# Gated linear attention by tiles: row and column halves of the array in alternation, later norms, v projections in 512 columns, and an earlier copy of x

**Profiler page.** One profiled execution on the slowest core, in us unless ns is written; L12 is line 12 of the kernel. 1 busy time (PEld: TensorE's weight loads), 2 busy tenths in 40 slices (PEclk: granted clock), 3 DMA queues, 4 the chain that ended last, 5 costly groups with the idle time before them and its releaser, 6 DMA issues.

```text
span 1412.7 us, 20763 instructions
## 1 busy us (share of the span) xinstructions
PE 1374.8 (97%) x9037; PEld 1307.1 (93%) x9037; DVE 818.3 (58%) x944; ACT 529.0 (37%) x742; POOL 389.5 (28%) x299
## 2 busy tenths in 40 slices
PE   7999999999999999998999999999999999999997
PEld 6998989999999999988899877998989898999996
DVE  5256586765655556476433454648686565555655
ACT  6123252542434334334333222425254243433434
POOL 3241143333333233123001100015243332423314
PEclk9999999999999999999999999999999999999999
DMA  7322123122222212334141321321412212222232
GB/s 239 99 68 68 54 80 122 60 90 90 68 97 75 90 61 90 106 119 158 44 136 61 122 87 60 139 71 68 156 61 90 90 61 90 89 90 61 90 110 114
DMA packets 92073, 131.50 MB, mean 93 GB/s; under 512 B 2559, under 2 KB 76107, under 8 KB 91214
## 3 DMA queue, kind: packets, MB, share of 16 engines
q1 hardware_dynamic: 87328, 108.64, 23.4%
q0 software_dynamic: 3808, 19.42, 4.0%
q10 hardware_dynamic: 846, 2.11, 0.4%
HBM read 114.42 MB, written 15.74 MB: 92 GB/s over the span
## 4 chain that ended last, share of the span: by engine, by line
PE 77%; DVE 12%; ACT 4%; issue 3%; POOL 3%; DMA 1%; POOLq 0%; DVEq 0%; SPq 0%; ACTq 0%
PE ps L585 25%; PE ps L576 17%; PE ps L666 8%; PE ps L621 6%; PE ps L1126 4%; PE ps L780 4%; PE ps L835 4%; PE ps L822 3%; POOL x L2248 2%; DVE wl L1187 1%; DVE wl L1349 1%; PE ps L1099 1%; PE ps L1112 1%; DVE up L1416 1%; DVE up L1395 1%
## 5 line engine op out<-in xcount | busy, mean ns | idle before, releaser
L1187 DVE TENSOR_TENSOR wl<-stage,wh 128x2048 fp32r<-128x2048 f32 x54 | 130.9, 2424 | 81.1 <-ACT wh L1828 44.4
L2317 POOL TENSOR_TENSOR wsum<-stage 128x512 f32<-128x512 f32 x36 | 47.5, 1319 | 401.9 <-DVE wl L1349 248.3
L1819 ACT ACTIVATE wh<-stage 128x2048 fp32r<-128x2048 f32 x44 | 84.0, 1908 | 167.9 <-PE ps L576 96.9
L1349 DVE TENSOR_TENSOR wl<-wsum,wh 128x2048 fp32r<-128x2048 f32 x36 | 82.5, 2291 | 30.1 <-ACT wh L1848 29.8
L1914 ACT ACTIVATE gate<-ps 128x320 f32<-128x320 f32 x72 | 31.2, 434 | 143.0 <-PE ps L585 143.0
L1342 DVE TENSOR_TENSOR wbl<-stage,wbh 128x1024 fp32r<-128x1024 f32 x36 | 44.4, 1232 | 67.2 <-ACT wbh L1838 67.2
L576 PE MATMUL ps<-xh,wh 128*128 128x320 f32 x320 | 73.8, 312 | 3.9 <-DVE qk L1193 2.4
L576 PE MATMUL ps<-xl,wh 128*128 128x320 f32 x320 | 73.5, 311 | 0.0
L576 PE MATMUL ps<-xh,wl 128*128 128x320 f32 x320 | 73.5, 311 | 0.0
L621 PE MATMUL ps<-wh,xh 128*128 128x256 f32 x240 | 68.1, 284 | 0.0
L621 PE MATMUL ps<-wh,xl 128*128 128x256 f32 x240 | 67.9, 283 | 0.0
(11 more groups left out here) (374 smaller groups left out, 4511.3 us busy)
## 6 DMA issues: line engine op xcount, KB each, us to landing
stage<-w_ffn_gate SPq DMA_DIRECT2D x22, 1024.0 KB, 5.4
stage<-w_ffn_up SPq DMA_DIRECT2D x22, 1024.0 KB, 5.3
stage<-w_ffn_down SPq DMA_DIRECT2D x22, 1024.0 KB, 5.0
stage<-w_in_odd SPq DMA_DIRECT2D x12, 1024.0 KB, 5.4
x_spill<-x POOLq DMA_DIRECT2D x3, 2560.0 KB, 9.1
x<-x_spill SPq DMA_DIRECT2D x3, 2560.0 KB, 10.4
stage<-w_in_even SPq DMA_DIRECT2D x6, 1024.0 KB, 5.0
stage<-w_out_even SPq DMA_DIRECT2D x4, 1024.0 KB, 4.9
```

Of the source, the lines that this page charges most:

```text
L1187: dve.tensor_tensor(wl[:, s].rearrange("p k c -> p (k c)"), stage[:, s, :], f32(wh[:, s].rearrange("p k c -> p (k c)")), ALU.subtract).the ...
L1349: dve.tensor_tensor(wsl[:, u % 2, :], wsum[:].rearrange("p i c -> p (i c)"), f32(wsh[:, u % 2, :]), ALU.subtract).then_inc(w_lo, 1)
L1819: act.activation(wsh[:, u % 2, :], flat_stage(u), ACT.Copy).then_inc(w_hi, 1)
```

**Old kernel.**

| | us |
|---|---|
| median of 3 runs | 1415.53 (1415.29 to 1416.31) |
| the profiled execution's own time | 1414.55 |
| its span in the profile | 1412.7 |
| PE busy | 1374.8 (97%) |
| DVE busy | 818.3 (58%) |
| ACT busy | 529.0 (37%) |
| POOL busy | 389.5 (28%) |
| DVE in 775.6 to 897.8 us (the attention stage) | 62.65 |
| DVE updates of the state S, L1773 | 13.2 in 32 |
| DVE scaling of the normed output, L1727 | 8.6 in 20 |
| ACT copy of x at the end, L2038 | 1.0 each |

**Reference program.**

```python
# layer 0 (even): z = h @ w_in, v = layer_norm(gelu(z[..., 1024:1536]))
# layer 1 (odd), 4 heads, DK = 128, DV = 256, CHUNK = 64:
def step(s, inp):
    qi, ki, vi, bi = inp
    b_last = bi[:, :, -1:, :]
    q_dec = qi * jnp.exp(bi)
    k_inv = ki * jnp.exp(-bi)
    k_to_end = ki * jnp.exp(b_last - bi)
    att = jnp.where(mask, jnp.einsum('bhik,bhjk->bhij', q_dec, k_inv), 0.0)
    o = jnp.einsum('bhik,bhkv->bhiv', q_dec, s) + jnp.einsum('bhij,bhjv->bhiv', att, vi)
    s_new = jnp.exp(b_last[:, :, 0, :])[..., None] * s + jnp.einsum('bhjk,bhjv->bhkv', k_to_end, vi)
    return s_new, o
...
o = rms_norm(o, g_onorm.reshape(GLA_HEADS, GLA_DV)).reshape(B, L, D_V)
y = (o * jax.nn.silu(r)) @ w_out
```

**Modification.** The two chunks of a tile are taken together. Keys times values (`kvp`) are made for a pair of heads, the rows of the even and the odd chunk in alternation, each into a bank of its own. Queries times states (`o`) follow for the whole tile, the output halves in alternation. There are three state buffers, VectorE updates two states per pair of heads, and the norm is a step of its own, placed in `CORE` behind the next tile's first pair. The streams' states alternate their rows too. The v projections move 512 columns over four blocks of the width per unit, with loads cut to match. The transfer of x back waits for the last state and output. At the end x is copied ahead of the right squares for tiles 1 to 3.

```diff
-        ("kv", 0, 0), ("out", 0), ("r", 2), ("kv", 0, 1), ("out", 1), ("kv", 1, 0), ("scores", 0), ("r", 3), ("kv", 1, 1), ("r", 4),
-        ("chunk", 0), ("chunk", 1), ("scores", 1), ("r", 5), ("chunk", 2), ("turn", 0, 0), ("chunk", 3), ("turn", 0, 1), ("r", 6),
-        ("out", 2), ("kv", 2, 0), ("r", 7), ("kv", 2, 1), ("out", 3), ("kv", 3, 0), ("scores", 2), ("r", 8), ("kv", 3, 1),
-        ("turn", 1, 0), ("r", 9), ("turn", 1, 1), ("chunk", 4), ("chunk", 5), ("scores", 3), ("turn", 4, 0), ("r", 10), ("turn", 4, 1),
-        ("r", 11), ("chunk", 6), ("turn", 2, 0), ("chunk", 7), ("turn", 2, 1), ("r", 12), ("r", 13), ("turn", 3, 0),
+        ("kv", 0, 0), ("out", 0), ("r", 2), ("kv", 0, 1), ("out", 1), ("kv", 1, 0), ("scores", 0), ("r", 3), ("kv", 1, 1),
+        ("scores", 1), ("r", 4), ("kvp", 0, 0), ("r", 5), ("kvp", 0, 1), ("o", 0),
+        ("kvp", 1, 0), ("norm", 0), ("r", 6), ("kvp", 1, 1), ("turn", 0, 0), ("r", 7), ("turn", 0, 1), ("o", 1),
+        ("out", 2), ("kv", 2, 0), ("norm", 1), ("r", 8), ("kv", 2, 1), ("out", 3), ("scores", 2), ("kv", 3, 0), ("r", 9), ("kv", 3, 1),
+        ("turn", 1, 0), ("scores", 3), ("turn", 1, 1), ("kvp", 2, 0), ("r", 10), ("kvp", 2, 1), ("o", 2),
+        ("kvp", 3, 0), ("norm", 2), ("r", 11), ("kvp", 3, 1), ("turn", 4, 0), ("o", 3), ("turn", 4, 1), ("norm", 3), ("r", 12),
+        ("turn", 2, 0), ("r", 13), ("turn", 2, 1), ("turn", 3, 0),
...
-        S = at("S", o_gate, [2, HEADS, DV])
+        S = [at("S0", o_gate, [HEADS, DV]), at("S1", o_gate + 4096, [HEADS, DV]), at("S2", o_x + 16384, [HEADS, DV])]
...
+            for i in range(2):
+                load(U_V + i, a["w_in_even"][0, i * SG:(i + 1) * SG, U_V * UW:])
...
+            for j in range(4):
+                p, i = divmod(j, 2)
+                load(U_VV + j, w_in[i * SG:(i + 1) * SG, D + p * SG:D + (p + 1) * SG])
...
+            sp.wait_ge(s_done, 8)
+            sp.wait_ge(o_full, 4)
             sp.dma_start(x[:].rearrange("p k n -> p (k n)"), a["x_spill"]).then_inc(x_back, 16)
...
-                    for k in range(KB):
-                        for n, (w, mv_) in enumerate(((wh, xh), (wl, xh), (wh, xl))):
-                            last = pe.matmul(ps[:, bank[t], half * UW:(half + 1) * UW], mv_[:, k, tile(t)], w[:, u % 2, k, :],
-                                             start=(k == 0 and n == 0), stop=(k == KB - 1 and n == 2))
+                    for k in range(4):
+                        for n, (w, mv_) in enumerate(((vh, xh), (vl, xh), (vh, xl))):
+                            last = pe.matmul(ps[:, bank[t], :], mv_[:, 4 * i + k, tile(t)], w[:, k, :],
+                                             start=(i == 0 and k == 0 and n == 0), stop=(i == 1 and k == 3 and n == 2))
...
+                for odd in range(2):
+                    for q in (2 * i, 2 * i + 1):
+                        rows_ = slice(32 * q, 32 * q + 32)
+                        ins = pe.matmul(ps[:, KV_BANK + q % 2, odd * DV:(odd + 1) * DV], km[odd][rows_, tile(h)],
+                                        vv[rows_, 4, h * DV:(h + 1) * DV], start=True, stop=True)
...
+            def keys_values(t, p):
+
+                kv_free(("kvp", t, p))
+                if t == 0 and p == 0:
+                    pe.wait_ge(cleared, 3)
+                for h in (2 * p, 2 * p + 1):
+                    for odd in range(2):
+                        rows_ = slice(CHUNK * odd, CHUNK * odd + CHUNK)
+                        last = pe.matmul(ps[:, KV_BANK + odd, (h % 2) * DV:(h % 2 + 1) * DV], kend[rows_, t, tile(h)],
+                                         vv[rows_, t, h * DV:(h + 1) * DV], start=True, stop=True)
+                last.then_inc(kv_full, 1)
+
+            def frames_out(t):
+
+                pe.wait_ge(att_done, t + 2)
+                pe.wait_ge(o_normed, O_NORMED[t] - 1)
                 for h in range(HEADS):
+                    pe.matmul(span(O_BANK, D)[:, h * DV:(h + 1) * DV], att[:, t % 2, tile(h)], vv[:, t, h * DV:(h + 1) * DV],
+                              start=(h % 2 == 0), stop=False, skip_group_check=True)
+                pe.wait_ge(s_mid, 2 * t + 2)
                 for h in range(HEADS):
+                    for odd in range(2):
+                        c = 2 * t + odd
+                        out = span(O_BANK, D)[CHUNK * odd:CHUNK * odd + CHUNK, h * DV:(h + 1) * DV]
+                        last = pe.matmul(out, qk[:, h, c * CHUNK:(c + 1) * CHUNK], state(c)[:, h, :], start=False, stop=True, skip_group_check=True)
                 last.then_inc(o_full, 1)
...
+                elif what == "kvp":
+                    t, p = n
+                    dve.wait_ge(kv_full, 2 * t + p + 1)
+                    if t:
+                        dve.wait_ge(o_full, t)
+                        dve.wait_ge(s_done, 2 * t + p - 1)
+                    else:
+                        dve.wait_ge(x_spilled, 16 * 2)
+                    for odd in range(2):
+                        c = 2 * t + odd
+                        if odd:
+                            dve.wait_ge(s_mid, 2 * t + p + 1)
+                        for h in (2 * p, 2 * p + 1):
+                            last = dve.scalar_tensor_tensor(state(c + 1)[:, h, :], state(c)[:, h, :], elast[:, h, c:c + 1],
+                                                            ps[:, KV_BANK + odd, (h % 2) * DV:(h % 2 + 1) * DV], ALU.mult, ALU.add)
+                        last.then_inc(s_done if odd else s_mid, 1)
+                elif what == "norm":
+                    normed(n[0], list(range(HEADS)))
...
                 for t in range(1, 4):
+                    x_copy(t)
                     square_right(t)
-                    x_copy(t)
                     square_left(t)
```

More of the change, by code:

```diff
@@ L108, in is_norm @@
 def is_norm(what, n):
-    return (what == "kv" and n[1] == 1) or (what == "chunk" and n[0] % 2 == 1)
+    return what == "norm" or (what == "kv" and n[1] == 1)
 _NORMS = [(what, n[0]) for what, *n in CORE if is_norm(what, n)]
 SO_NORMED = [_NORMS.index(("kv", h)) + 1 for h in range(HEADS)]
-O_NORMED = [_NORMS.index(("chunk", 2 * t + 1)) + 1 for t in range(PROMPT // P)]
+O_NORMED = [_NORMS.index(("norm", t)) + 1 for t in range(PROMPT // P)]
 TURNS = [tuple(n) for what, *n in CORE if what == "turn"]
@@ L296, in encoder @@
         dist_done, dist_exp, head_done = sem("dist_done"), sem("dist_exp"), sem("head_done")
+        s_mid = sem("s_mid")
         kt_full, kt_done, km_done, cleared = (sem(n) for n in ("kt_full", "kt_done", "km_done", "cleared"))
@@ L392, in tile, with state @@
             return slice(t * P, (t + 1) * P)
+        def state(c):
+            return S[(c + 1) % 3]
         def norm_banks(g):
@@ L530, in _ @@
             sp.dma_start(xin[:, 4, :], a["x_sample"].rearrange("b s d -> (b s) d")).then_inc(x_load[4], 16)
-            for u in range(1, U_OUT0):
+            for u in range(1, U_V):
                 load(u, a["w_in_even"][0, :, u * UW:(u + 1) * UW], wait=u >= 2)
+            for i in range(2):
+                load(U_V + i, a["w_in_even"][0, i * SG:(i + 1) * SG, U_V * UW:])
             for m in range(4):
@@ L540, in _ @@
                     load(U_G, w_in[:, w_in.shape[1] - P:])
-            for j in range(8):
-                load(U_VV + j, w_in[:, D + j * UW:D + (j + 1) * UW])
+            for j in range(4):
+                p, i = divmod(j, 2)
+                load(U_VV + j, w_in[i * SG:(i + 1) * SG, D + p * SG:D + (p + 1) * SG])
+            for j in range(4):
+                load(U_R + j, w_in[:, 2 * D + j * UW:2 * D + (j + 1) * UW])
             for m in range(4):
@@ L611, in seven, with frames_unit @@
                 product(acc_bank(g, 0), alone(u, 2), T4, False).then_inc(w_used, 1)
-            def frames_unit(u, bank, half, wait=None, event=None):
+            def frames_unit(u, bank, i, wait=None, event=None):
                 pe.wait_ge(w_lo, u + 1)
+                vh, vl = views(u, 4, SG, 0, SG)
                 for t in range(TT):
@@ L1052, in scores, with kv_free @@
                 last.then_inc(att_full, 1)
-            def stream_states(h, i):
[L1056 to L1066, removed]
+            def kv_free(step):
+                if before(step, "kv"):
+                    pe.wait_ge(ss_done, 4 * before(step, "kv"))
+                if before(step, "kvp"):
+                    pe.wait_ge(s_done, before(step, "kvp"))
+            def stream_states(h, i):
+                kv_free(("kv", h, i))
+                for odd in range(2):
[4 more added lines that the diff above has]
+                        if odd:
+                            ins.then_inc(skv_full, 1)
             def stream_out(h):
@@ L1075, in stream_out @@
                 elif h == 3:
-                    pe.wait_ge(o_normed, O_NORMED[1])
+                    pe.wait_ge(o_normed, O_NORMED[before(("out", 3), "o") - 1])
                 if h >= 2:
@@ L1086, in stream_out @@
                 last.then_inc(so_full, 1)
[L1088 to L1093, removed]
```

(27 more changed lines are left out.)

**Predicted.** TensorE was taken to bound the kernel where the change acts, busy 122.20 of 122.20 us in the attention stage. 4.7 + 14.4 + 1.0 - 2.5 = 17.6 us, 1415.5 to about 1398 us, range 1394 to 1405.

**After the run.** Change in run time: -1.1%.

The changed kernel took 1399.38 us (median of 4, 1398.70 to 1400.93) against 1415.84 us, a ratio of 0.9885 with a 95% interval of 0.987 to 0.990. The likeliest time forecast was 1398 us, in a range of 1394 to 1405. The profiled execution took 1399.33 us, with a span of 1397.5 us.

A forecast was written before the change was run, and what follows sets the result against it.

The forecast's parts named there:

- nearly a factor of two: Attention stage: keys times values 15.4 to about 8.3 us, queries times states 15.0 to about 7.7, a gain of 14.4 us.
- because neighbours use the same half: Attention stage: eight instructions ran one after another, 1.92 and 1.87 us, as neighbours share an array half; the change alternates halves.
- The v projections: Six units, 720 matmuls of 256 columns become 360 of 512: 86.4 us become 81.7, a gain of 4.7 us.
- The stalls: New TensorE waits, from the later norm and a tile's turn one r piece later: 2.5 us allowed in all.
- the move of the norm: Norm now behind the next tile's first states, counted among new waits; the squares' wait alone was 2.2 us per norm.
- The end: At the kernel's end, the earlier copy of x releases the last tile's transposes by about 1 us.
- The way to slower that the prediction named: Halves do not overlap, TensorE waits out norm and state updates at four tiles: 23 us against 5.7, about 1433; slower 0.03.

**Why the prediction came out near, and which of its steps did not.**

**The main cause.** The time fell mainly because, in the attention stage, the two chunks of a tile use different halves of TensorE's array close enough together to run at the same time, and TensorE had no idle time there. TensorE was busy 122.20 of 122.20 us there and is busy 108.29 of 111.49 now. With the same instructions in the same order, but both chunks on one half of the array (the odd half's work is left out), the stage took 125.97 us and the kernel 1413.81 us: the halves alone are worth 14.5 us of the stage. The prediction said nearly a factor of two and 14.4 us of work; sixteen queries times states went from 3.60 us on one half to 1.88 on two, eight keys times values from 1.92 to 1.06, factors of 1.9 and 1.8, and the busy time fell by 13.9 us. The Trainium skill, in "TensorEngine Tiling (Array Packing)", section "Theoretical Speedup", gives up to 2 times where a dimension is at most 64; the traces agree with 1.8 and 1.9.

**The reason it gave for the old cost was too narrow.** The prediction said the old instructions ran one after another "because neighbours use the same half", and took alternation for the remedy. With four instructions on one row half and then four on the other, keys times values took 1.07 us, as with alternation. With eight and then eight on the column halves the sixteen took 2.79 us, between 1.88 and 3.60. What mattered here is that work for the other half stands within about four instructions, not that it stands next. Before the change it did not: a chunk's eight instructions of one half were followed by matmuls that need the other parts of the array as well. Runs of four were tried on row halves alone and runs of eight on column halves alone, so whether both kinds of half have the same reach is open.

**The v projections** were forecast to gain 4.7 us. Units of v went from 14.40 to 13.63 us in layer 0 and four of them from 57.59 to 54.43 in layer 1: 1.5 + 3.2 = 4.7 us. Putting 256 columns back gave the old durations again.

**The stalls** were put at 2.5 us, and 3.2 were measured, but not from the norms, to which the prediction ascribed them. TensorE waited 1.3 us for the streams' state updates, 1.2 us for the copy of one transpose and 0.6 us for the first tile's state. The state updates behind the first and the last of these waits stand in VectorE's order directly behind its split of the next weights into their low part, 2.28 us each time; no run moved that split. This step failed in its cause, and that its number came near is luck: no wait of TensorE in the changed kernel ends with a norm, and the later norm saves time. With each norm directly behind its output again, VectorE idled for the squares while the next states were due, TensorE waited 4.3 us more and the stage took 116.07 us instead of 111.49. The forecast read the move of the norm as a risk; it is what lets VectorE keep up with a faster TensorE.

**The end**, from the last long run of products on, was forecast to gain 1 us, and 1.8 were measured (65.76 to 63.93). The forecast is about one copy of x, 1.0 us. TensorE's wait for that copy was 1.6 us, since the copy stood behind the squares and those behind VectorE; with it gone the chain of the last tiles runs through TensorE. With the old order put back, the wait was there again (2.1 us) and the end took 66.74 us. The ends also differ by something else: GpSimd waits for the load of the last norm's gain, and its first product with it began 36.6 us into the end in that run, 35.7 before the change and 35.3 in the changed kernel. From there on, the three took 30.2, 30.1 and 28.6 us, so the order itself is worth about 1.5 us.

**The sum.** 13.9 - 3.2 + 4.7 + 1.8 = 17.2 us, against 17.6 forecast. The profiled spans differ by 15.2 us, because about 2 us went elsewhere in the profiled pair: 1.6 us between the output projection and the last long run of products, 0.4 us ahead of the v projections of layer 1. The medians differ by 16.5; the profiled execution before was itself 1.3 us under its median. Of the 2 us, 1.2 lie at the norm behind the output projection: VectorE's `diag`, the operand from which TensorE spreads that norm, took 1.14 us in the changed kernel's trace and 0.47 before, and the spread behind it 1.33 us against 0.80. Of the seven traces of kernels with the change `diag` took 1.14 us in three and 0.48 in four, so it is not shown to be a price of the change.

The way to slower that the prediction named, no overlap and a norm waited out in every tile, was tried in its two parts: without the overlap the stage is 14.5 us longer, with the norm at its old place 4.6 us longer, and neither alone makes the kernel slower than before. Added, which no run did, they would make about 1399.4 + 14.5 + 4.6 = 1418.5 us, an estimate, and not the 1433 that it named.

**What to carry to other kernels.**

Where TensorE is the limit and a matmul uses half the rows or half the columns, bring work for the other half within a few instructions of it and check the pair's rate from start to start; here eight instructions on one half followed by eight on the other lost about half of the gain (2.79 us, between 3.60 and 1.88). Then look at what the engine behind TensorE does in order: a wait for a third engine in VectorE's list (squares, a power) belongs behind the updates that TensorE needs next. Matmuls of 512 columns instead of two of 256 save the fixed part of each, here 2 x 0.120 - 0.227 = 0.013 us.

**What the runs showed of the hardware that was not expected.**

Instructions for one half of the array don't hold back those for the other until they are done. Eight on one column half and then eight on the other took 2.79 us, where one half alone needs 0.225 us for each (3.60 / 16). The starts in the trace of that run show how, in each of the four tiles: four instructions start alone, 0, 0.27, 0.48 and 0.70 us in; then come four pairs, the first at 0.91 and 0.92 us; then four alone again. Two instructions of one half never start so near each other (0.21 us or more apart on one half alone). So the second start of the first pair is the other half's first instruction, the ninth in the program, beside the fifth and ahead of the sixth to eighth. An explanation, not shown, is that a few instructions wait for their half while later ones go ahead. The Trainium skill, in "TensorE: Matmul & The Clock Gate", section "The mechanism", says that matmuls keep program order in their starts and ends. By that rule the ninth would start no sooner than 7 x 0.225 = 1.6 us and the group would take about 3.4 us; the 2.79 us measured do not fit, and the measurement decides.

VectorE and GpSimd can hold each other up. GpSimd's addition and VectorE's `diag`, in order of time in the changed kernel:

```profile
948.87 1.10 POOL L2272 TENSOR_TENSOR x<-x,y 128x320 f32<-128x320 f32 x1 [0.80 <-DVE y L1314]
949.17 1.14 DVE L1229 TENSOR_TENSOR diag<-cst,small 64x320 f32<-64x320 f32 x1
```

Before the change the same pair, with the same 0.3 us between the starts, took 1.49 and 0.47 us: one or the other of the two gives way. Over the seven traces with the change, `diag` took 1.14 us in three and 0.48 in four. When it is VectorE, as here, TensorE waits longer (1.4 us against 0.8 before), since the spread of the norm needs `diag`. The Trainium skill, in "GPSIMD Engine Reference", section "Key points", says that GpSimd shares its SBUF interfaces with VectorE and that VectorE instructions with two SBUF inputs contend; these two rows agree, and no run here isolates it.
